# Keeping the turned and split x in DRAM between the projection and the merging of a two-layer encoder kernel

**Profiler page.** How to read it: one execution, slowest core, us unless ns; L and a number is a source line. 1 busy time by engine, 2 the same in 40 slices (tenths; PEclk the granted TensorE clock), 3 DMA queues, 4 the chain that set the end, 5 groups by cost and what they waited for, 6 DMA issues and landing times. The chain is left out here.

```text
span 3986.1 us, 37367 instructions
## 1 busy us (share of the span) xinstructions
PE 3362.8 (84%) x11224; PEld 1872.1 (47%) x11224; DVE 2483.9 (62%) x6526; ACT 846.5 (21%) x2385; POOL 1703.0 (43%) x1326
## 2 busy tenths in 40 slices
PE   6997998999887877777779789979998777887886
PEld 4775887444333333333358668844443333333332
DVE  3327234767777777777641643277777777778775
ACT  1236232111111111111122543211111111111111
POOL 0334444444445544544524344433444444444442
PEclk8999998999999989999999999989998899888988
DMA  8231223999999999999932212269999999999997
GB/s 202 91 100 43 90 94 115 399 404 410 421 421 421 421 413 420 414 406 421 417 135 90 74 64 95 95 267 406 403 422 421 421 422 415 421 417 413 412 417 297
DMA packets 193793, 1218.91 MB, mean 306 GB/s; under 512 B 20560, under 2 KB 26720, under 8 KB 61664
## 3 DMA queue, kind: packets, MB, share of 16 engines
q0 software_dynamic: 147456, 1073.81, 65.4%
q1 hardware_dynamic: 46176, 143.20, 11.3%
HBM read 1206.71 MB, written 9.44 MB: 305 GB/s over the span
## 5 line engine op out<-in xcount | busy, mean ns | idle before, releaser
L1272 POOL DMA_INDIRECT uv_ring<-uv_tab,idx_all x1024 | 1211.0, 1183 | 1420.8 <-PE psum L1559 1323.7
L1389 DVE CUSTOM_DVE_ANT_0 uv_ring<-uv_ring,x 128x1024 f32<-128x1024 f32 x1024 | 1234.5, 1223 | 576.8 <-DMA uv_ring<-uv_tab,idx_all 576.3
L1558 PE MATMUL psum<-uv_ring,diag 128*128 128x512 f32 x2048 | 1156.3, 648 | 435.2 <-ACT diag L1520 434.9
L1559 PE MATMUL psum<-uv_ring,diag 128*128 128x512 f32 x2048 | 1117.4, 629 | 0.0
L1558 PEld LDWEIGHTS psum<-uv_ring,diag 128*128 128x128 f32 x2048 | 400.0, 205 | 1014.4 <-ACT diag L1520 601.9
L1559 PEld LDWEIGHTS psum<-uv_ring,diag 128*128 128x128 f32 x2048 | 417.4, 204 | 543.9 <-issue 543.9
L1520 ACT ACTIVATE diag<-ident,weight 128x128 f32<-128x128 f32 x1024 | 341.7, 392 | 515.0 <-DVE weight L1406 257.6
L1512 ACT ACTIVATE th<-z_in 128x4 f32<-128x4 f32 (+1 forms) x262 | 53.4, 204 | 1542.2 <-DVE z_in L1394 1542.2
L547 POOL TENSOR_TENSOR w_lo<-raw_mw,w_hi 128x1024 fp32r<-128x1024 f32 x96 | 229.7, 2392 | 326.6 <-POOLq L546 326.6
L1538 PE MATMUL psum<-xT,wq 128*128 128x512 f32 (+2 forms) x576 | 250.6, 554 | 13.4 <-DMA wq<-w_q 8.3
L547 POOL TENSOR_TENSOR y_lo<-raw_w,y_hi 128x1024 fp32r<-128x1024 f32 x56 | 136.3, 2434 | 245.5 <-POOLq L546 245.5
(11 more groups left out here) (208 smaller groups left out, 3612.7 us busy)
## 6 DMA issues: line engine op xcount, KB each, us to landing
raw_mw<-w_merge SPq DMA_DIRECT2D x96, 512.0 KB, 3.3
raw_w<-w_proj SPq DMA_DIRECT2D x56, 512.0 KB, 3.3
wq<-w_q SPq DMA_DIRECT2D x36, 576.0 KB, 8.2
uv_ring<-uv_tab,idx_all POOLq DMA_INDIRECT x1024, 16.7
wm<-w_mem SPq DMA_DIRECT2D x4, 2048.0 KB, 22.8
bias_rows<-ext_sb SPq DMA_DIRECT2D x1, 5120.0 KB, 56.2
bias_odd<-bias_rows SPq DMA_DIRECT2D x2, 2048.0 KB, 8.7
bias_even<-bias_rows SPq DMA_DIRECT2D x2, 1536.0 KB, 7.3
```

Source lines behind the costliest of these rows:

```text
L1272: nc.gpsimd.indirect_dma_start(ring[:, slot, :], None, uv_rows, bass.IndirectOffsetOnAxis(ap=idx_all[:, unit, k:k + 1], axis=0)).then_inc( ...
L1389: done = mark(nc.vector.tensor_tensor_reduce(u, u, tokens, 1.0, 0.0, ALU.mult, ALU.add, z[:, g % 2, k:k + 1]))
L1558: pe.matmul(acc(tile, 0), d, v[:, 0:512], start=False, stop=last)
L1559: pe.matmul(acc(tile, 1), d, v[:, 512:1024], start=False, stop=last).then_inc(row_free, 1)
```

**Starting point.**

| what | value |
|---|---|
| median of 3 runs | 3988.69 us |
| profiled execution: its time, its span | 3988.0 us, 3986.1 us |
| TensorE busy (matmul) | 3362.8 us, 84% |
| VectorE busy | 2483.9 us, 62% |
| GpSimd busy | 1703.0 us, 43% |
| ScalarE busy | 846.5 us, 21% |
| DMA moved | 1218.91 MB, mean 306 GB/s |
| `merge` of layer 0, first and last rounding of its weights | 390.9 us to 653.1 us |
| `merge` of layer 1, first and last rounding of its weights | 2330.3 us to 2592.2 us |

**Computes.**

```python
def hybrid_layer(x, ...):
    qa, ka, va, qb, kb, vb, qm, gate_pre = jnp.split(x @ w_in, offsets, axis=-1)
    ...                                            # ya, yb, ym: three attentions
    gates = jax.nn.sigmoid(gate_pre.reshape(b, s, N_BRANCH, d) + b_gate)
    merged = (gates[:, :, 0] * (ya @ w_br_a)
              + gates[:, :, 1] * (yb @ w_br_b)
              + gates[:, :, 2] * (ym @ w_br_m))
    x = layer_norm(ALPHA * x + merged @ w_out, ln1_g, ln1_b)
    x = layer_norm(ALPHA * x + peer_ffn(x, w_query, sub_keys, u_tab, v_tab), ln2_g, ln2_b)
    return x
```

**Modification.** After the split in the projection, ScalarE's queue stores `x_hi` and `x_lo` (2 MB each) to a tensor in DRAM. SyncE waits for these stores at the end of the projection. In the merging, the turn on TensorE, the rounding on ScalarE and the subtraction on VectorE are gone; ScalarE's queue loads both parts after the rounding of the first weights, and TensorE waits for them ahead of the first gate unit (k = 2) in place of ahead of the first unit.

```diff
--- before.py
+++ after.py
@@ -66,6 +66,7 @@
 
 
     bias_d = nc.dram_tensor("bias_rows", (NT, L * BH, P * EXT), F32, kind="Internal").ap()
+    x_split_d = nc.dram_tensor("x_split", (2, P, DC, T), F32, kind="Internal").ap()
     kv_d = nc.dram_tensor("memory_kv", (L, P, 2, UNIT), F32, kind="Internal").ap()
     uv_rows = uv_tab.rearrange("l e d -> (l e) d")
     out_t = out.rearrange("b (t p) d -> p (b t) d", p=P)
@@ -370,11 +371,11 @@
                     mkT = att("mkT", [P, MH, MEM])
                     mv = att("mv", [P, MEM // P, MH * P])
 
-                    project(nc, layer, layer_sem, kv_stored, s_ext, banks, y_hi, y_lo, kv_d, swap_halves, cosT, sinT,
+                    project(nc, layer, layer_sem, kv_stored, s_ext, banks, y_hi, y_lo, x_split_d, kv_d, swap_halves, cosT, sinT,
                             w_proj, projT, va, va_mid, vb, mkT, mv, ring, turn_and_split, unit_products)
                     attend(nc, layer, is_uneven, layer_sem, banks, ident, sink_b, bias_d, projT, va, va_mid, vb, mkT, mv,
                            y_hi, y_lo)
-                merge(nc, layer, layer_sem, banks, x, y_hi, y_lo, w_merge, bgate, ln1, gb1, moments1, rstd1, stats1, var_eps1,
+                merge(nc, layer, layer_sem, banks, x, y_hi, y_lo, x_split_d, w_merge, bgate, ln1, gb1, moments1, rstd1, stats1, var_eps1,
                       minus_half, stats_of,
                       ring, turn_and_split, unit_products)
 
@@ -560,7 +561,7 @@
         return self.hi[:, s, lo:hi], self.lo[:, s, lo:hi]
 
 
-def project(nc, layer, layer_sem, kv_stored, rows_stored, banks, y_hi, y_lo, kv_d, swap_halves, cosT, sinT,
+def project(nc, layer, layer_sem, kv_stored, rows_stored, banks, y_hi, y_lo, x_split_d, kv_d, swap_halves, cosT, sinT,
             w_proj, projT, va, va_mid, vb, mkT, mv, ring, turn_and_split, unit_products):
 
     with ExitStack() as ctx:
@@ -578,7 +579,7 @@
         raw_used = [layer_sem(f"raw_used{s}") for s in range(2)]
         swapped = [layer_sem(f"swapped{s}") for s in range(2)]
         rope_step = [layer_sem(f"rope_step{s}") for s in range(2)]
-        kv_in = layer_sem("kv_in")
+        kv_in, x_kept = layer_sem("kv_in"), layer_sem("x_kept")
         v_full = layer_sem("v_full")
         v_taken = [layer_sem("v_taken_act"), layer_sem("v_taken_dve")]
 
@@ -604,6 +605,7 @@
                 sp.dma_start(mkT[:, :, :].rearrange("p h m -> p (h m)"), kv_d[layer, :, 0, :]).then_inc(kv_in, 16)
                 sp.dma_start(mv[:, :, :].rearrange("p m h -> p (m h)"), kv_d[layer, :, 1, :]).then_inc(kv_in, 16)
                 sp.wait_ge(kv_in, 32)
+                sp.wait_ge(x_kept, 32)
 
             @block.tensor
             def _(pe):
@@ -666,6 +668,10 @@
                     act.sem_inc(raw_used[s], 1)
                 split_act(act, lambda: ring.round_unit(act, 0))
                 ring.round_unit(act, 1)
+
+                act.wait_ge(x_split, 2 * NT)
+                act.dma_start(x_split_d[0], x_hi.bitcast(F32)).then_inc(x_kept, 16)
+                act.dma_start(x_split_d[1], x_lo.bitcast(F32)).then_inc(x_kept, 16)
                 with act.Fori(0, N_ROPE // 2):
                     for s in range(2):
                         ring.wait_used(act, s)
@@ -983,7 +989,7 @@
                                             ALU.mult).then_inc(normed, 1)
 
 
-def merge(nc, layer, layer_sem, banks, x, y_hi, y_lo, w_merge, bgate, ln1, gb1, moments1, rstd1, stats1, var_eps1,
+def merge(nc, layer, layer_sem, banks, x, y_hi, y_lo, x_split_d, w_merge, bgate, ln1, gb1, moments1, rstd1, stats1, var_eps1,
           minus_half, stats_of,
           ring, turn_and_split, unit_products):
 
@@ -999,8 +1005,7 @@
         bg = sb("bg", [P, 3, DC])
         gate = sb("gate", [P, 3, T])
         part = sb("part", [P, 3, T])
-        turn_pe, split_act, split_dve, x_split = turn_and_split("merge", x_hi, x_lo)
-        bg_in, gb_in = layer_sem("bg_in"), layer_sem("gb1_in")
+        bg_in, gb_in, x_back = layer_sem("bg_in"), layer_sem("gb1_in"), layer_sem("x_back")
 
         branch_full = [layer_sem(f"branch_full{i}") for i in range(2)]
         gate_out = [layer_sem(f"gate_out{i}") for i in range(3)]
@@ -1030,8 +1035,6 @@
                 def weights(s, c):
                     return ring.part(s, c * P, (c + 1) * P)
 
-                turn_pe(pe)
-                pe.wait_ge(x_split, 2 * NT)
                 with pe.Fori(0, DC // 2):
                     for jj in range(2):
                         for k in range(5):
@@ -1041,6 +1044,8 @@
                                 pe.wait_ge(banks_free[i], 1)
                                 pe.sem_inc(banks_free[i], -1)
                             ring.take(pe, s)
+                            if k == 2:
+                                pe.wait_ge(x_back, 32)
                             if k == 0:
                                 mm = unit_products(pe, banks[3][:, :], [(weights(s, c), split_y(c)) for c in range(8)],
                                                    True, True)
@@ -1070,7 +1075,10 @@
 
             @block.scalar
             def _(act):
-                split_act(act, lambda: ring.round_unit(act, 0))
+                ring.round_unit(act, 0)
+
+                act.dma_start(x_hi[:, :, :].bitcast(F32), x_split_d[0]).then_inc(x_back, 16)
+                act.dma_start(x_lo[:, :, :].bitcast(F32), x_split_d[1]).then_inc(x_back, 16)
                 ring.round_unit(act, 1)
                 act.wait_ge(bg_in, 16)
                 with act.Fori(0, DC // 2) as pair:
@@ -1101,8 +1109,6 @@
 
                 for i in range(3):
                     dve.sem_inc(gate_free[i], 1)
-                split_dve(dve)
-                dve.wait_ge(x_split, 2 * NT)
                 for i in range(3):
                     dve.sem_inc(banks_free[i], 1)
                 with dve.Fori(0, DC) as j:
```

**Forecast.** The prediction took the kernel to be bound by TensorE products where the change acts. It summed -1 (start) + 0 to 2 (delayed weights) + 0 (clock) to about 3988 us, no measurable change, with a range of 3982 to 3994 us.

**Effect.** About level: a run takes 0.18% more time than it did.

The kernel after takes 3994.11 us (median of 12 runs, 3986.49 to 3998.68 us), the kernel before 3986.85 us (median of 12 runs, 3982.52 to 3989.49 us). The ratio is 1.0018, with a 95% interval of 1.0010 to 1.0025: slower by 7.3 us, or 0.18%. That is within 0.2%, but clear of zero and 0.1 us above the top of the predicted range.

A forecast was written before the change was run, and what follows sets the result against it.

The forecast's parts named there:

- The merging's start is held by the first weights, so the missing turn gives 0.5 us per layer: Merging's start: 8.6 us of work goes, but the first weights still hold it, gaining 0.5 us per layer, 1 us in two.
- x is loaded in 10 to 13 us, and 16.9 us are there: Merging: both 2 MB loads together take 10 to 13 us, within the 16.9 us before x is first needed.
- Delays of weights beside the transfers cost 0 to 1 us per layer: Stores beside weight loads: a load delayed by a few microseconds is mostly hidden, costing 0 to 1 us per layer.
- The granted clock falls as before, for a difference of 0, 1 us per layer either way: Merging's first products: clock low as before after about 8 us of waiting, difference 0, with 1 us per layer either way.
- The stores delay two units in each projection and x lands late in each merging, for 12 us in all: Projections and mergings: stores delay two weight units, loads land late, about 3 us each, 12 us in all, 4000 us; held unlikely.

**Why the prediction was wrong: a unit of weights stood in the same DMA engines as x.**

Forecast was 3988 us, no measurable change, in a range of 3982 to 3994 us. Measured was 3994.11 us against 3986.85 us, 7.3 us slower (ratio 1.0018, 1.0010 to 1.0025). That the change stays within 0.2% held; the range and the size did not. The forecast's sum, -1 us for the start, 0 to 2 us for delayed weights and 0 for the clock on 3988.69 us, has its middle at 3988.7 us and not at 3988 us; that changes nothing in what follows.

**The main cause.** The 4 MB transfers of x delay the third unit of weights, the first that the gate products take. In layer 0's merging this unit's 512 KB landed 11.1 us after the issue, where a unit lands in 3.3 us otherwise (10.0 us in layer 1); ScalarE's rounding and GpSimd's subtraction follow it, and TensorE waited 2.89 and 1.77 us ahead of the first gate unit. In layer 1's projection the stores did the same to the third unit (rounded 10.5 us after its issue), and TensorE waited 0.35 and 1.07 us. Together these waits are 6.1 us. The first gate products came only 2.3 and 1.1 us later than before, since the start came 0.76 and 1.17 us earlier, while a longer stretch at the lower clock took 0.1 and 0.5 us of that again. Layer 1's projection took 1.5 us more. The four touched stages (projection and merging of both layers) were 5.0 and 6.1 us longer in two traces of the kernel after. The merging's part has the same cause in both (waits of 2.72 and 2.32 us in the second). The projection's 1.5 us doesn't: in the second trace TensorE started that stage at a granted clock of about 0.5, needed the late unit later and never waited for it, and the 1.5 us are the lower clock's. That the loads make the wait in the merging, and not the missing turn, was shown by a kernel that did both: it turned x and also loaded the 4 MB to an unused place, and TensorE still waited 3.34 and 2.34 us. That the transfer beside it makes the unit late was shown by a kernel that issued half of the loads only after this unit had landed: the unit then landed in 5.4 us and no wait for weights was left.

**"The merging's start is held by the first weights, so the missing turn gives 0.5 us per layer": right in its reason, half of the size.** The first product came 0.76 us (layer 0) and 1.17 us (layer 1) earlier than before, though turning and splitting had filled 8.2 us (386.80 to 394.98 us; the 8.6 us of the forecast run to the first product). They had lain behind the load, the rounding and the split of the first weights.

**"x is loaded in 10 to 13 us, and 16.9 us are there": held in its effect, 2 us short in its size.** In layer 0 all of x had landed 15.0 us after the issue of the first of its two loads, and in neither layer did TensorE wait for x in the kernel after. This was the wrong transfer to watch.

**"Delays of weights beside the transfers cost 0 to 1 us per layer": this step failed.** It priced only the stores in the projection, and in the merging it asked whether x lands in time and not what x does to the weights. The waits for late weights were 2.9 us in layer 0 (all in the merging) and 3.2 us in layer 1 (1.77 us in the merging, 1.42 us in the projection). The numbers for that were in the profile before: ScalarE needed the third unit as soon as TensorE had used the first, 8.7 us after its load's issue (394.95 to 403.66 us), and two transfers of 2 MB fill the DMA engines for 9.9 us at the 422 GB/s that is the best slice of its page.

```profile
394.95 3.23 SPq L527 DMA_DIRECT2D raw_mw<-w_merge  x2
...
403.66 1.28 ACT L536 ACT_TABLE_LOAD   x1 [8.79 <-ACTq L535]
```

In the kernel after, the weights' queue moved nothing in the first 3 us behind the load's issue, while x's moved 1.28 MB; in the kernel before the same load had moved 77 packets after 2 us. From 4 to 8 us the two queues moved 84 and 82 packets, but those of x were 1.38 MB and those of the weights 0.34 MB, so the weights got 20% of the bytes. The unit landed at 408.6 us, just after the last of x (408.5 us). The Trainium skill, page "DMA: Bandwidth & Descriptors", section "Queues, rings and completion order", states that each DMA engine goes round the queues that have work, a packet at a time, with 9 to 17 descriptors as typical of a packet. The equal counts agree with turns between the queues. But one turn here was one packet of the profile, and that is one row of a partition (a transfer has 144 of them, nine for each of 16 engines: eight rows and a small one); if such a row is a descriptor, the turns in this trace were finer than those 9 to 17. The 3 us of nothing don't follow from such turns, and their cause stays open.

**"The granted clock falls as before, for a difference of 0, 1 us per layer either way": held within that 1 us in the mergings, but the clock moved elsewhere too.** The wait ahead of the first product was 9.60 and 9.32 us, not about 8 us. The clock was 0.50 when the first product started, before and after, and full after 4.9 and 5.3 us of products in layer 0, after 4.4 and 5.4 us in layer 1. Two other kernels show more. In those that turn x in the merging and store it in the projection, all four mergings started at full clock after waits of 4.24 to 4.32 us, about as long as the 4.08 and 4.21 us of the kernel before, and fell to 0.50 later; from the first product to the end of the second unit they took 12.8 us. The kernel before took 13.5 and 13.2 us, and all six mergings without the turn took 13.5 to 13.7 us, each from a clock of 0.50. So without the turn the clock was always low, and with it in two of six. In the projection of layer 1, which the forecast didn't ask about, the clock started low in the second trace of the kernel after and cost the 1.5 us there. With the stores alone TensorE's waits of 1.85 and 1.07 us there were followed by a clock of 0.77, and the stage took 4.5 us more than before, so that a wait of 1 to 2 us went with a loss greater than itself. One such trace doesn't show that the wait brought the fall on.

**"The stores delay two units in each projection and x lands late in each merging, for 12 us in all": the forecast's own way to the other side, held unlikely.** At 4000 us it lies 5.9 us off, and the forecast 6.1 us. Two units did land late beside each layer's stores, but that cost a wait of 1.42 us in one layer only, and it was the weights and not x that came late in the mergings.

**What stays open.** The touched stages explain 5.0 us of the 5.2 us between the first two traces, and 6.1 us of the 9.1 us between the second trace of the kernel after and that of the kernel before. The medians differ by 7.3 us, and by 9.5 us in the second measurement (ratio 1.0023, 1.0013 to 1.0033), so 2.3 and 3.4 us of them have no cause shown, and of the 6.1 us in the second trace 1.5 us are the lower clock's. The attention of layer 0 was 3.3 and 3.4 us longer in the two traces of the kernel after, with a granted clock of 0.86 in 16 us where the one trace of the kernel before had 1.00. But the kernel before shows the same fall, 0.87, in layer 1, and there the kernel after has 1.00 in one trace and 0.90 in the other. Whether the change makes the fall more frequent in layer 0 wasn't settled. The retrievals went up by 0.7 and down by 1.5 us, then up by 2.9 and down by 3.0 us, with no sign of their own. The totals of the variants, 3.1 us above before with the stores alone, 5.6 us with x both turned and loaded and 4.4 us with the loads in halves, each have an interval some 0.18% wide, so their order was not resolved: the cause rests on the waits in the traces, and there is one trace of each variant.

**What to carry to other kernels.**

When a bulk transfer is moved beside a stream of small loads, ask first what it does to the small loads, and not only whether it lands in time itself: find the next small load that is issued while it runs, and the slack until that load's first reader. Count its share by packets and not by queues, since here 4 KB packets got a fifth of the bytes beside 16 KB packets. And before work is taken away, see which wait ends last at that point: 8.2 us of turning and splitting were worth 0.8 to 1.2 us here, less than the load that replaced them cost. Last, when a stage grows by the expected amount, look whether the expected wait is in the trace: here the same 1.5 us were a wait in one trace and a lower clock in the other.

**What the runs showed of the hardware.**

- Two queues with work shared the DMA engines packet for packet: 84 packets of 16 KB and 82 of 4 KB in 4 us. So a 512 KB load took 11.1 us beside a 4 MB load, and up to 13.0 us beside a 4 MB store, against 3.3 us alone.
- The landing went with the order of issue, down to a fraction of a microsecond. In layer 0's projection of the kernel after, the weights' load was issued 0.03 us ahead of the stores (106.82 and 106.85 us); its queue moved 31 packets in the second microsecond, and the load landed in 7.6 us (7.6 to 7.8 us in all five traces with stores). In layer 1's it came 0.33 us behind them (2052.81 and 2052.48 us); its queue moved nothing for 3 us, and the load landed in 10.4 us (10.1 to 12.0 us in four traces). In a fifth trace, of the kernel that both turned and loaded x, it came 0.02 us behind the stores and landed in 8.8 us. Layer 0 also needed the unit later, 8.7 us after its load's issue, since its products ran at a clock of 0.50, and had no wait.
- After a wait of 9.60 us the granted clock was no lower than after one of 4.08 us: 0.50 in both, for 5.3 and 4.9 us of products in layer 0 (5.4 and 4.4 us in layer 1). After waits of 4.24 to 4.32 us in two other kernels the first product still ran at full clock, so that nearly equal waits ended at either level.
